# Residual asked for sooner, the odd layer's last operand split by pairs, selected values three a slot, gated branch's steps spaced

### What is the reference?

```python
# even layer (ab_mixer)
xn = rms_norm(h, prm['ln_ab'][li])
q, k, v, z_a, u_b, v_b, z_b = jnp.split(xn @ prm['w_in_ab'][li], split_points(AB_SIZES), axis=-1)
...
v_n = layer_norm(v_b, prm['ln_sgu'][li])
o_b = u_b * chunk_spatial_mix(v_n, prm['ws_b'][li], prm['bs_b'][li])
y = jnp.concatenate([o_a * jax.nn.silu(z_a), o_b * jax.nn.silu(z_b)], axis=-1) @ prm['w_out_ab'][li]
# odd layer (nsa_mixer): three attention branches o merged by gates g, times silu(z), then w_out_c
# compressed blocks, top-k selected blocks gathered from a paged cache, sliding window
# after every layer
h += mixer_output
h += sigmoid(h @ Wg[i]) * (p[i] @ Wp[i])
```

### What was edited?

The read of the residual in the even layer is asked for inside AB2's last block instead of after OUT0's first quarters, it no longer waits for the `state_b` stores to land (ScalarE waits for them later, before it writes over their tiles), and VectorE waits for it just before the first `add_block` instead of before OUT0's first split. In the odd layer the read is asked for after one more quarter of weights, and its wait is moved likewise. The operand of OUT1 is multiplied and split in eight pairs, beginning in CZ's last two slots, instead of in four groups after CZ. The sample rows' values take three units a slot for every row (two rows took two in some slots), so that they end two slots sooner. The gated branch's layer norm steps are spread over two more slots.

```diff
--- before.py
+++ after.py
@@ -234,7 +234,7 @@
         DV_AT = DP_AT + 2
         DV_END = DV_AT + AG * B
         LN_AT = 12 * SLOTS + 1
-        VN_AT = LN_AT + 9
+        VN_AT = LN_AT + 11
         MIX_AT = VN_AT + 4
         CAT_AT = MIX_AT + 4
         assert CAT_AT >= DV_END + 2
@@ -356,11 +356,15 @@
         VU = {}
         t_ = 5
         for b_ in range(B):
-            parts = (3, 3, 3, 3, 2, 2, 2, 2) if b_ in (2, 5) else (3, 3, 3, 3, 3, 3, 2)
+            parts = (3, 3, 3, 3, 3, 3, 2)
             for n_, size in enumerate(parts):
                 VU[t_] = list(range(20 * b_ + sum(parts[:n_]), 20 * b_ + sum(parts[:n_ + 1])))
                 t_ += 1
-        assert t_ == 63
+        assert t_ == 61
+
+
+        CAT1_MUL = {62: (0, 1, 2), 63: (3, 4, 5), 64: (6,), 65: (7,)}
+        CAT1_UP = {63: (0, 1), 64: (2, 3, 4), 65: (5, 6), 66: (7,)}
 
         smx = cols(5)
         s_new = cols(2)
@@ -512,17 +516,17 @@
                     sp.wait_ge(sem("qz_set"), 1)
                     sp.dma_start(ws_nat, A["ws_b"][0].rearrange("g t s -> t g s")).then_inc(sem("ws_in"), 16)
                     sp.dma_start(bs, A["bs_b"].broadcast_to([P, 8, P])).then_inc(sem("ws_in"), 16)
+                if m == 15:
+                    sp.wait_ge(sem("vn_taken"), 16)
+                    sp.dma_start(A["state_b_v_prompt"].rearrange("b l c n -> (b l) c n"), vn_nat[:, 1, :]).then_inc(sem("b_out"), 16)
+                    sp.dma_start(A["state_b_v_sample"].rearrange("b l s n -> b (l s n)"), vn_s).then_inc(sem("b_out"), 16)
+                    sp.wait_ge(sem("mixed"), 8)
+                    sp.wait_ge(sem("oTd"), B)
+                    sp.wait_ge(sem("spilled"), 16)
+                    sp.dma_start(hs, resid).then_inc(sem("resid_in"), 16)
             for q in range(4):
                 quarter(OUT0, w_o, 0, 0, q)
                 page(0, 5, 0, q)
-            sp.wait_ge(sem("vn_taken"), 16)
-            sp.dma_start(A["state_b_v_prompt"].rearrange("b l c n -> (b l c) n"), vn_nat[:, 1, :]).then_inc(sem("b_out"), 16)
-            sp.dma_start(A["state_b_v_sample"].rearrange("b l s n -> b (l s n)"), vn_s).then_inc(sem("b_out"), 16)
-            sp.wait_ge(sem("mixed"), 8)
-            sp.wait_ge(sem("oTd"), B)
-            sp.wait_ge(sem("b_out"), 32)
-            sp.wait_ge(sem("spilled"), 16)
-            sp.dma_start(hs, resid).then_inc(sem("resid_in"), 16)
             for m in range(16):
                 for q in range(4):
                     if m:
@@ -582,13 +586,14 @@
             w_o1 = A["w_out_c"][0].rearrange("(k p) n -> p k n", p=P)
             for q in range(4):
                 quarter(OUT1, w_o1, 0, 0, q)
-            sp.wait_ge(sem("OT_taken"), 2 + B)
-            sp.wait_ge(sem("cu_o_taken"), 32)
-            sp.wait_ge(sem("spilled"), 32)
-            sp.dma_start(hs, resid).then_inc(sem("resid_in"), 16)
             for m in range(1, 8):
                 for q in range(4):
                     quarter(OUT1 + m, w_o1, 0, m, q)
+                    if (m, q) == (1, 0):
+                        sp.wait_ge(sem("OT_taken"), 2 + B)
+                        sp.wait_ge(sem("cu_o_taken"), 32)
+                        sp.wait_ge(sem("spilled"), 32)
+                        sp.dma_start(hs, resid).then_inc(sem("resid_in"), 16)
                 if m == 1:
 
                     sp.wait_ge(sem("x_lo"), 8 * (CAT1 + 1))
@@ -894,10 +899,10 @@
                     if g == AG - 1:
                         act.wait_ge(sem("c_used"), AV + NP + 3 * b + 3)
                         nc.scalar.copy(Od[:, b % 2, :], XB[0][:, 0:256]).then_inc(sem("dO_taken"), 1)
-                if s == LN_AT + 3:
+                if s == LN_AT + 4:
                     act.wait_ge(sem("ln_steps"), 2)
                     nc.scalar.activation(sq8, xc, ACT.Square).then_inc(sem("ln_sq"), 1)
-                elif s == LN_AT + 6:
+                elif s == LN_AT + 7:
                     act.wait_ge(sem("ln_sum"), 2)
                     nc.scalar.activation(pnewT, XB[1][:, 0:T], ACT.Sqrt, bias=eps, scale=1.0 / 1024).then_inc(sem("ln_root"), 1)
                 elif VN_AT <= s < MIX_AT:
@@ -922,7 +927,7 @@
                 if t == 1:
                     cat_up(7)
                 if t == 24:
-                    act.wait_ge(sem("resid_in"), 16)
+                    act.wait_ge(sem("b_out"), 32)
                 if t - 1 in PLE0:
                     ple_chunk(0, PLE0[t - 1], 2 + PLE0[t - 1] % 2)
                 if m == 7 and s >= 1:
@@ -1075,6 +1080,17 @@
                 act.wait_ge(sem("cu_o"), u + 1)
                 nc.scalar.copy(proj[:, 40 + u // 2, tileT(u % 2)], XB[3][:, 0:P]).then_inc(sem("cu_o_taken"), 1)
 
+            def out_up(p):
+
+                last = CZ + 7
+                a = slice(2 * p, 2 * p + 2)
+                act.wait_ge(sem("x_tmp"), 8 * CAT1 + p + 1)
+                if p < SLOTS - 1:
+                    act.wait_ge(sem("w_used"), 7 + 7 * last + p + 1)
+                else:
+                    act.wait_ge(sem("proj_made"), 4 + 2 * last + 2)
+                nc.scalar.copy(xh[:, a, :], cat[:, a, :]).then_inc(sem("x_hi"), 1)
+
             def z_rows(m):
 
                 for j in range(2 * m, 2 * m + 2):
@@ -1105,13 +1121,16 @@
                             pc_exps(x // 2 + 2)
                 if s == 1 and m >= 1:
                     z_rows(m - 1)
+                for p in CAT1_UP.get(t, ()):
+                    out_up(p)
             for x in CU[8 * SLOTS - 1]:
                 pc_out(x // 2)
             z_rows(7)
-            upper_x(CAT1, cat)
             for t in range(8 * SLOTS):
                 m, s = t // SLOTS, t % SLOTS
                 upper(OUT1 + m, s)
+                for p in CAT1_UP.get(8 * SLOTS + t, ()):
+                    out_up(p)
                 if t == 24:
                     for k in range(2):
                         act.wait_ge(sem("pT_made"), k + 3)
@@ -1459,18 +1478,19 @@
                     dve.wait_ge(sem("proj_free"), 4 + 64)
                     ln_add(xc)
                 elif s == LN_AT + 1:
+                    ws_lower(0)
+                elif s == LN_AT + 2:
                     ln_centre()
-                elif s == LN_AT + 2:
-                    ws_lower(0)
-                elif s == LN_AT + 4:
+                elif s == LN_AT + 3:
+                    ws_lower(1)
+                elif s == LN_AT + 5:
                     dve.wait_ge(sem("ln_sq"), 1)
                     ln_add(sq8)
-                    ws_lower(1)
                 elif s == LN_AT + 6:
                     first_weights()
-                elif s == LN_AT + 7:
+                elif s == LN_AT + 8:
                     ln_scale()
-                elif s == LN_AT + 8:
+                elif s == LN_AT + 10:
                     sample_rows()
                 elif MIX_AT <= s < MIX_AT + 4:
                     mixed(2 * (s - MIX_AT))
@@ -1492,7 +1512,6 @@
                 link(nc.vector.tensor_tensor(scr[:, 4 + j % 4, :], scr[:, j % 4, :], proj[:, j, :], ALU.mult))
                 nc.vector.tensor_tensor(hs[:, j, :], scr[:, 4 + j % 4, :], hs[:, j, :], ALU.add).then_inc(sem(f"h_new{layer}"), 1)
 
-            dve.wait_ge(sem("resid_in"), 16)
             for m in range(8):
                 for s in range(SLOTS):
                     lower(OUT0 + m, s)
@@ -1504,6 +1523,8 @@
                         hidden_low(H0, s - 1)
                     if (m, s) == (5, 5):
                         compressed(0, 5, CMP_B)
+                if m == 0:
+                    dve.wait_ge(sem("resid_in"), 16)
                 add_block(OUT0, m)
             dve.sem_inc(sem("x_tmp"), 8)
             dve.sem_inc(sem("h_new0"), 4)
@@ -1754,6 +1775,21 @@
                 src = XB[2][:, 0:P].rearrange("p (h b g) -> p b h g", h=CH, b=B)[:, b]
                 dst = proj[:, 40:56, S + b].rearrange("p (h g) -> p h g", h=CH)
                 nc.vector.tensor_tensor(dst, src, vn4[:, b], ALU.add).then_inc(sem("OT_taken"), 1)
+
+            def out_pair(p):
+
+                a = slice(2 * p, 2 * p + 2)
+                if p == 0:
+                    dve.wait_ge(sem("OT_taken"), 2 + B)
+                dve.wait_ge(sem("cu_o_taken"), 4 * p + 4)
+                dve.wait_ge(sem("z_silu"), 8 + 2 * p + 2)
+                nc.vector.tensor_tensor(cat[:, a, :], cat[:, a, :], proj[:, a, :], ALU.mult).then_inc(sem("x_tmp"), 1)
+
+            def out_low(p):
+
+                a = slice(2 * p, 2 * p + 2)
+                dve.wait_ge(sem("x_hi"), 8 * CAT1 + p + 1)
+                nc.vector.tensor_tensor(xl[:, a, :], cat[:, a, :], xh[:, a, :].bitcast(F32), ALU.subtract).then_inc(sem("x_lo"), 1)
 
             for t in range(8 * SLOTS):
                 for b in range(B):
@@ -1802,26 +1838,25 @@
                 for b in range(B):
                     if last_at[b] == t - 2:
                         add_new(b)
+                for p in CAT1_MUL.get(t, ()):
+                    out_pair(p)
+                for p in CAT1_UP.get(t, ()):
```

(29 more changed lines are left out.)

### What does the profiler show before the change?

The page is one execution under the profiler, slowest core; times in us unless marked ns, Lnnn a source line. Parts: engine busy times, 40 slices in busy tenths (PEclk is TensorE's granted clock), DMA queues, the critical chain, the costliest instruction groups (busy, mean ns, idle before and its releaser), DMA issues.

```text
span 1778.4 us, 43576 instructions
## 1 busy us (share of the span) xinstructions
PE 1699.6 (96%) x17439; PEld 1572.0 (88%) x17439; DVE 1102.4 (62%) x1902; ACT 815.6 (46%) x1707; POOL 188.0 (11%) x360
## 2 busy tenths in 40 slices
PE   6999999988999979999998999999999999989998
PEld 5899999988888779999988988888888888889998
DVE  4478888777645664355559997744565444464554
ACT  5344444444334443354575444443445545444554
POOL 3000000000000000000000003333323343300000
PEclk9999999999999989999999999999999999999999
DMA  7888888753587768678774557887777888774564
GB/s 254 303 273 278 274 268 280 237 168 107 162 278 256 253 220 306 214 246 278 244 222 136 153 163 230 253 269 232 240 223 236 281 259 262 233 244 142 155 190 133
DMA packets 287238, 407.01 MB, mean 229 GB/s; under 512 B 18655, under 2 KB 223102, under 8 KB 286022
## 3 DMA queue, kind: packets, MB, share of 16 engines
q1 hardware_dynamic: 260338, 320.52, 56.3%
q0 software_dynamic: 26624, 83.92, 14.8%
q10 hardware_dynamic: 92, 0.02, 0.0%
HBM read 391.95 MB, written 12.45 MB: 227 GB/s over the span
## 4 chain that ended last, share of the span: by engine, by line
PE 77%; DVE 16%; ACT 2%; issue 2%; DMA 2%; SPq 0%; ACTq 0%; DVEq 0%; POOLq 0%; POOL 0%
PE PJ L1882 49%; PE XB L2285 4%; PE XB L1908 4%; DVE w_low L1157 4%; PE XB L2297 2%; PE XB L2373 2%; PE XB L2163 2%; PE XB L2354 1%; DVE scr L1176 1%; PE XB L2022 1%; PE XB L2329 1%; DVE proj L1176 1%; PE XB L1925 1%; PE XB L1982 1%; ACT w_up L683 1%
## 5 line engine op out<-in xcount | busy, mean ns | idle before, releaser
L1882 PE MATMUL PJ<-xh,w_up 128*128 128x264 f32 x3072 | 921.5, 300 | 30.0 <-DVE w_low L1157 17.6
L1882 PE MATMUL PJ<-xl,w_up 128*128 128x264 f32 x3072 | 874.7, 285 | 0.0
L1882 PE MATMUL PJ<-xh,w_low 128*128 128x264 f32 x3072 | 873.8, 284 | 0.0
L1157 DVE TENSOR_TENSOR w_low<-wring,w_up 128x512 fp32r<-128x512 f32 x768 | 524.7, 690 | 407.8 <-ACT w_up L683 383.8
L683 ACT CAST w_up<-wring 128x512 fp32r<-128x512 f32 x768 | 473.6, 618 | 411.4 <-PE PJ L1882 394.3
L1882 PEld LDWEIGHTS PJ<-xh,w_up 128*128 128x128 f32 x3072 | 581.5, 189 | 52.6 <-issue 20.2
L1882 PEld LDWEIGHTS PJ<-xl,w_up 128*128 128x128 f32 x3072 | 581.0, 189 | 3.1
L1882 PEld LDWEIGHTS PJ<-xh,w_low 128*128 128x128 f32 x3072 | 578.8, 188 | 0.0
L651 POOL DMA_DIRECT2D cring<-in_cache_c_sel_kv_dram x256 | 137.3, 536 | 1314.1 <-issue 1020.2
L974 ACT COPY kcmp<-XB 128x512 f32<-128x512 f32 x80 | 46.8, 585 | 149.9 <-PE XB L2285 149.8
L1551 DVE COPY kcmp<-XB 128x512 f32<-128x512 f32 x80 | 55.3, 691 | 74.3 <-PE XB L2285 73.1
(11 more groups left out here) (328 smaller groups left out, 1501.3 us busy)
## 6 DMA issues: line engine op xcount, KB each, us to landing
wring<-in_w_in_ab_dram SPq DMA_DIRECT2D x144, 512.0 KB, 4.7
cring<-in_cache_c_cmp_kv_dram SPq DMA_DIRECT2D x128, 512.0 KB, 5.4
cring<-in_cache_c_sel_kv_dram POOLq DMA_DIRECT2D x256, 256.0 KB, 3.9
wring<-in_w_in_c_dram SPq DMA_DIRECT2D x112, 512.0 KB, 4.4
wring<-in_w_ple_gate_dram SPq DMA_DIRECT2D x64, 512.0 KB, 4.5
cring<-in_cache_a_kv_dram SPq DMA_DIRECT2D x48, 512.0 KB, 5.0
wring<-in_w_out_ab_dram SPq DMA_DIRECT2D x32, 512.0 KB, 3.8
cring<-in_cache_c_win_kv_dram POOLq DMA_DIRECT2D x64, 256.0 KB, 4.4
```

What stands on the lines that cost most here:

```text
L1157: nc.vector.tensor_tensor(w_low[:, e % NE], raw(e), w_up[:, e % NE].bitcast(F32), ALU.subtract).then_inc(sem("w_lo"), 1)
L1882: ins = nc.tensor.matmul(PJ[(2 * bl + c) % 4][:, 0:T], w[:, e % NE, k, tileT(c)], x[:, kx, :], start=(kx == 0 and w is w_up and x is xh), ...
```

### What were the times without the change?

| what | value |
|---|---|
| median of 3 executions | 1782.42 us |
| the profiled execution's own time | 1780.31 us |
| its span | 1778.4 us |
| PE busy | 1699.6 us (96%) |
| DVE busy | 1102.4 us (62%) |
| ACT busy | 815.6 us (46%) |
| chain that ended last | PE 77%, DVE 16%, ACT 2%, issue 2%, DMA 2% |
| 620 to 640 us: PE busy, granted clock, DMA share | 20.00 us, 1.00, 0.46 |
| 640 to 665 us: PE busy, granted clock, DMA share | 14.27 us of 25, 0.80, 0.80 |
| 665 to 690 us: PE busy, granted clock, DMA share | 25.00 us, 0.99, 0.92 |
| 1560 to 1572 us: PE busy, granted clock, DMA share | 7.75 us of 12, 0.73, 0.52 |

### Faster or slower?

Faster: a run takes 1.3% less time than it did.

The changed kernel took 1759.22 us (median of 4, 1757.83 to 1763.17) against 1782.02 us before (median of 4). The ratio is 0.9871, 95% interval 0.9859 to 0.9883, which is 20.9 to 25.1 us of 1782: faster by 1.3%.

The account below looks back on a forecast made before the run. TensorE was taken to bound the kernel, standing still for others where the change acts. The terms 12.2 - 2 + 7.6 - 2 + 3 = 18.8 us take 1782.4 to 1763.6 us, expected between 1758 and 1771.

Parts of the forecast that it names:

- its net term: Even layer's residual at OUT0: 12.2 us removed, less 2 us taken back.
- The gross term: OUT0: TensorE's 10.7 us idle plus 1.5 us for the fallen clock behind it, 12.2 us removed.
- the 2 us taken back for DMA traffic: OUT0: the residual's 8.8 us of DMA time now stands ahead of the first quarters, costing 2 us.
- 7.6 us gross, 2 back: OUT1: 6.31 us wait and 1.3 us slow matmuls go; later pairs behind ScalarE and the residual read cost 2 us.
- The norm: predicted 3 us: Norm: VectorE's long steps cost TensorE 3.0 and 1.1 us; spacing them should save 3 us.
- The values: predicted nothing: Sample rows' values: their packing changes no amount of work, so nothing is counted.
- The strongest risk: OUT0 and OUT1: delayed weights bring both stops back as DMA waits, denser values starve in CZ; about 1786 us.
- both stops: TensorE's stops at OUT0 (10.7 us idle) and at OUT1 (6.31 us wait for the first operand part).

### Why was the prediction right, and where its terms were off?

**The main cause.** The kernel became 22.8 us faster because TensorE's idle time at three places went away, with no work removed. Half of it, 11.7 us, is the even layer's residual. Before, SyncE asked for it only after stores had landed and 5.6 us into the output projection, while VectorE waited for it 13 us with no splitting of weights; TensorE ran out of split weights and stood 10.7 us. The store and the residual in SyncE's timeline before, and VectorE's wait (640 to 670 us):

```profile
645.19 0.36 SPq L520 DMA_DIRECT2D ut_state_b_v_sample_dram<-proj  x1
652.86 0.35 SPq L525 DMA_DIRECT2D proj<-resid_dram  x1
```

```profile
DVE w_low L1157 <- DMA proj<-resid_dram: 13.0, 1, 13.0
```

With only the ask moved forward and freed of the stores, the kernel took 1770.52 us against 1782.55, and the stop was 0.5 us. The other two places are the operand of the odd layer's output projection and the layer norm: with that operand again multiplied and split in four groups after the gate projection the changed kernel took 5.8 us longer, and with the norm's steps alone spaced the kernel before took 3.9 us less by the medians. With the residual's 12.0 us that makes 21.7 of the 22.8 us.

**The sum.** The prediction added up 18.8 us; the traces show 22.3. The residual gave 1.5 us more than its net term, the norm 1.5 more, the operand 0.15, and the odd layer's gate projection, counted as nothing, 0.3. The measured 1759.2 us lies 1.2 us inside the forecast's lower end of 1758: the causes were right, and two sizes were too small the same way.

**The residual: predicted 12.2 us gross, 2 back; measured 11.7 net.** The gross term was the wait plus the slowed matmuls behind it. In the trace before, the granted clock was 0.66 from 652 to 662 us, while TensorE did nothing, and 60 matmuls behind the stop took 8.83 us; after, as many took 7.54. The clock's two levels are 1.2 and 2.4 GHz. Behind the other stop, ahead of the odd layer's output projection, the granted clock was 0.50 from 1564 to 1566 us, the lower level, and matmuls started 0.22 us apart (timeline before):

```profile
1564.55 0.42 PE L1882 MATMUL PJ<-xl,w_up 128*128 128x264 f32 x1
1564.77 0.42 PE L1882 MATMUL PJ<-xh,w_low 128*128 128x264 f32 x1
```

The Trainium skill ("TensorE: Matmul & The Clock Gate", "Wait — 56ns, not 53.3ns?") gives the distance of back-to-back starts at the low clock as the columns over 1.2 GHz, which for 264 is 0.22 us; by that, the trace agrees. The step that was mis-sized is the 2 us taken back for DMA traffic: it measured 0.4 to 0.5 us. A quarter of the weights did land late (9.15 us from ask to landing, where the median of that load over the kernel before was 3.8), with a DMA share of 0.93 from 630 to 650 us, but splitting three slots ahead absorbed nearly all of it. The prediction also put the ask 25 us sooner, in a stretch with a DMA share of 0.46. It was 19 us, counted from the output projection's start, and the share in the trace before was already 0.86 from 630 to 650 us; that was still enough.

**Ask or wait.** The prediction named both, earlier ask and later wait, without saying which counts. The earlier ask is enough: alone it won 11.5 us at that place, the wait alone 8.3 us. With the wait alone the weights were asked for behind the residual and landed 9.73 us later. How the ask's gain divides between its place and the store wait that went with it stays open: by the trace before, SyncE's stand for the stores is 7.5 us of the delay. The Trainium skill ("DMA: Bandwidth & Descriptors", "Two DMAs through the same engine are not ordered") says that descriptors of one queue of one DMA engine start in order; the trace agrees in so far as the quarter asked for 0.4 us behind the residual took 9.73 us, and the residual itself 8.6 us.

**OUT1's operand: predicted 7.6 us gross, 2 back; measured 5.75 net.** This term was sized right. With the pairs taken back the kernel took 1765.01 us, 5.8 above the changed kernel, and TensorE's 6.3 us wait returned. The larger part of what came back did so as foretold: the later pairs stood behind the last gates' table load (1.28 us) and SiLU, and TensorE waited 1.7 us for operand parts. It also waited 0.7 us for weights. The prediction put this down to the residual, but the chain of the changed kernel goes there through a quarter that SyncE asked for 12.8 us behind the residual, and 0.4 us behind a 2 MB read of the next weights (`w_ple`). This was not tried apart. The start of the row is when it was asked for, and it took 11.55 us:

```profile
1556.50 11.55 DMA wring<-in_w_out_c_dram
```

**The norm: predicted 3 us; measured 4.5 alone and in the whole.** The step under-sized it by counting the two waits of 3.0 and 1.1 us and holding one back. Both went in full. Neither was a wait for split weights: TensorE waited for the norm's own results, a sum and the scaled values, which it used right behind VectorE's long step. Before, the second sum's matmul (L2069) starts 0.1 us after the reduction ends (timeline, start, us):

```profile
590.63 4.04 DVE L1358 TENSOR_REDUCE lnt<-proj 128x264 f32<-128x2112 f32 x1
...
594.77 0.71 PE L2069 MATMUL XB<-lnt,ones 128*128 128x264 f32 x2 [2.22 <-DVEq L1359]
```

After, TensorE's use stands one slot further behind the reduction. The same matmul (L2104) starts 2.3 us after the reduction's end and waits for nothing:

```profile
593.09 4.20 DVE L1377 TENSOR_REDUCE lnt<-proj 128x264 f32<-128x2112 f32 x1
...
599.57 0.61 PE L2104 MATMUL XB<-lnt,ones 128*128 128x264 f32 x2
```

The timed size is less sure: with the norm alone changed the gain was 1.2 to 4.8 us. The prediction also counted nothing for the clock here. In two other traces of the old norm code the granted clock was 0.89 from 585 to 600 us, behind the same 2.2 us wait, and the stretch was 1.5 us longer; in the trace before it was 1.00. How VectorE's new order of splits and steps shares in the gain was not tried apart.

**The values: predicted nothing; measured nothing clear.** The gate projection moved by 0.2 to 0.3 us with them, where kernels with the old values move by up to 0.6 us. Inside it the changed kernel falls back 3.0 us against the trace before by the start of the last block and regains it there: the same work, done earlier.

**The strongest risk did not come.** It was that both stops return as waits for DMA, at 1786 us. TensorE's waits for split weights were 0.4 us at the even layer's output projection and 0.7 us at the odd layer's.

### What carries over to other kernels?

When an engine that feeds the busiest one stops on a DMA, look first at when that DMA was asked for and what its issuing queue stood waiting for; a wait for an unrelated store ahead of it delays everything behind it, the next weights too. Here, with the early ask, the place of the wait hardly mattered (a stop of 0.5 against 0.4 us); with the wait alone moved, the late ask came back as late weights. When the busiest engine stands for the result of a long step elsewhere, place its use of that result a slot later, and price this by the full waits that it removes.

### What did the hardware show besides?

- In four of the six traces TensorE idles 4.0 to 4.5 us near 16 us, with nothing that the profile shows to wait for. In the other two it idles 3.6 us ahead of the same matmul, put down to VectorE. The program's block 3 starts between 1.5 us sooner and 2.1 us later than in the trace before, ahead of all changed code and whichever of the two it was, so blocks were compared by differences within a trace.
- From 650 to 675 us the changed kernel moved 370 GB/s and TensorE was busy 24.65 of 25 us: the traffic put ahead of OUT0 was made up without a stop of more than 0.4 us.
